# Attention scores as two full-height matmuls on stacked hi/lo operands, the forget bias in spare rows, and the mask matmul in fp32r

## The chip, the cores and the metric

The kernel runs on one core of one Trainium2 chip. The metric is device time in microseconds (us) of one launch. TensorE (PE in the profile) does the matmuls, VectorE (DVE), ScalarE (ACT) and GpSimd (POOL) the elementwise work, SyncE (SP) issues the DMAs. Each engine takes its instructions in the order of the program; semaphores tie the engines together.

## What is computed

One step of a two-layer encoder on 512 prompt frames and 64 sample frames with a cache of 256 past frames, width 1024. Layer 0 mixes by differential attention (DIFF: 8 heads with two score maps each, rotary positions), layer 1 by forgetting attention (FOX: 16 heads, a log-forget bias added to the scores); each is followed by a SwiGLU feed-forward part. The parts that matter here:

```python
def _diff_attend(q, k, v, q_pos, k_pos, lam):
    s = einsum('bqhd,bkhd->bhqk', q, k) * (DIFF_QK_DIM ** -0.5)
    p = softmax(where((k_pos // CHUNK) <= (q_pos // CHUNK), s, -inf))
    a = p[:, :, 0] - lam * p[:, :, 1]
    return einsum('bhqk,bkhe->bqhe', a, v)

def _fox_attend(q, k, v, cq, ck, q_pos, k_pos):
    s = einsum('bqhd,bkhd->bhqk', q, k) * (FOX_HEAD_DIM ** -0.5)
    s = s + cq[..., :, None] - ck[..., None, :]      # cumulated log forget values
    p = softmax(where(k_pos <= q_pos, s, -inf))
    return einsum('bhqk,bkhd->bqhd', p, v)
```

## The kernel before

Everything is held transposed, features on the 128 partitions and frames along the free axis. To keep fp32 accuracy with fp32r matmuls each operand is split into a rounded high part and the rest (hi and lo), and a product is three matmuls: hi by hi, hi by lo, lo by hi. The weights come in 200 units of 128 output features by 1024 (8 slices of 128 by 128). For each unit SP loads `w_raw`, ACT makes `w_hi` (`split`, L796), POOL makes `w_lo` (L1096), two slots alternating; `slice_` (L487) is six matmuls, three products on two halves of 288 frames.

**Groups and slots.** A mixer has 8 groups, each with two heads (DIFF: the two maps of one head) in the two halves of 64 partitions. A group projects K, Q and V (3 units, 24 slices), and each slice is a slot: in slot s of group g every engine first does what the tables `S_AT`, `T_AT`, `PVS_AT`, `PVP_AT` and the like give for slot s of the attention of group g-1, and then its work on group g. The tables order the work by hand; all waits are semaphores. The first group has no attention beside it, the second starts it one slot late, and the attention of group 7 runs beside the output projection. Groups 2 to 7 are a loop of three rounds of two.

**One score** (`score`, L525 to L546) is a query block i of 128 frames and a half h. Each group has ten, of widths 384 (four), 512, 256 and 128 (two each). It is three matmuls on 64 partitions (L537, L538, L539), in FOX a fourth on 128 (L543: `aug_l` by `aug_r`, which holds the forget bias in rows and picks the head), and a bf16 matmul of the identity by the mask (L545). The scores alternate between two banks of `sps`: score J waits until the exponential of score J-2 is done. DVE takes the row maximum (`row_max`, L1258), ACT the exponential with the row sum (`exps`, L887), DVE divides (`weigh`, L1270 to L1284), PE transposes `pr` into `tps` (`transpose_p`, L557), ACT and DVE split it (`take_p`, L903; `p_lo`, L1294). There is one `tps` buffer, so a transpose waits for the `p_lo` before it. `pv_prompt` (L600) and `pv_sample` (L590) multiply by V, whose transposes are taken by `take_v` of ACT (L868 to L874) and `v_lo` of POOL (L1105).

**K and Q of the next group.** DVE takes K from PSUM (`take_k`) in slot 8 and Q (`take_q`) in slot 16 (FOX 18). In DIFF the rotation needs the swapped halves (`swap` on ACT, L836, four copies), a product by POOL (`times_sin`, L1101) and a sum on DVE (`rotate`, L1242). Then `k_hi` (ACT, L849) and `k_lo` (DVE, L1246) run at slots 14 and 17 (FOX both 12), `q_hi` (ACT, L858) and `q_lo` (DVE, L1250) at slot 21 (FOX 20). FOX adds `aug_left` (DVE, L1328), two products. `qh`, `ql`, `kh` and `kl` have two buffers each. The first score of a group waits for all four splits. POOL's order in a DIFF group is: square of the head outputs, `v_lo`, `w_lo`, the two `times_sin`, and two more `w_lo`; ACT splits the second of these last units right behind `q_hi`.

## Time and profile before

| what | us |
|---|---|
| median of 3 runs (1628.5 to 1630.7) | 1629.31 |
| span of the profiled execution | 1627.6 |
| TensorE matmul busy | 1571.9 (97%) |
| VectorE, ScalarE, GpSimd busy | 613.6, 604.4, 605.6 (37 to 38%) |

The profiled execution has a span of 1627.6 us, 1.7 us under the median of the runs; what lies outside the span is no more than that. The span has six stages: the start and DIFF's first group to 45 us, the DIFF groups to 340, the output projection and the feed-forward part of layer 0 to 796, FOX's first group to 829, the FOX groups to 1150, and the rest of layer 1. TensorE is busy all the time by the count, but its matmuls overlap in that count, so a stage has to be read from the chain of waits and from start to start in the timeline.

### The profile page before, as it was taken

To read this page: it belongs to the slowest core of one execution; us is meant where nothing else is said; L and a number is where in the kernel's file an instruction comes from. 1 tells how busy PE (TensorE), PEld (TensorE's weight loads), DVE (VectorE), ACT (ScalarE), POOL (GpSimd) and SP (SyncE) were. 2 spreads that over 40 slices of the span, in tenths; PEclk is the share of its full clock that TensorE was granted. 3 is DMA by queue.
4 is the path that set the end of the run, shared out by engine and by line. 5 is a ranking of instruction groups with operands and counts; after the bars stand their busy time and mean duration, and the time that the engine had idled before them with its cause. 6 is when DMAs were issued, how large, how long until landed. Compare 5 with 4: busy or idle time off the path is not lost.

```text
span 1627.6 us, 29919 instructions
## 1 busy us (share of the span) xinstructions
PE 1571.9 (97%) x11071; PEld 1484.0 (91%) x11071; DVE 613.6 (38%) x1075; ACT 604.4 (37%) x1059; POOL 605.6 (37%) x292
## 2 busy tenths in 40 slices
...
DMA packets 41555, 123.76 MB, mean 76 GB/s; under 512 B 4624, under 2 KB 9232, under 8 KB 41504
## 3 DMA queue, kind: packets, MB, share of 16 engines
...
## 4 chain that ended last, share of the span: by engine, by line
PE 86%; DVE 6%; issue 3%; ACT 3%; DMA 0%; SPq 0%; POOL 0%; DVEq 0%; ACTq 0%; POOLq 0%
PE ps L487 70%; PE sps L537 3%; PE ops L600 2%; PE tps L557 2%; PE sps L543 2%; PE sps L539 2%; PE sps L538 2%; DVE qf L1242 1%; PE sps L545 1%; PE ops L590 1%; DVE acc L1200 1%; ACT qsw L836 1%; DVE qf L1215 1%; PE tps L571 1%; DVE aug_l L1328 1%
## 5 line engine op out<-in xcount | busy, mean ns | idle before, releaser
L1096 POOL TENSOR_TENSOR w_lo<-w_raw,w_hi 128x1024 fp32r<-128x1024 f32 (+1 forms) x199 | 470.9, 2367 | 851.5 <-ACT w_hi L796 851.5
L487 PE MATMUL ps<-xh,w_hi 128*128 128x288 f32 x2176 | 491.5, 308 | 20.8 <-DVE xl L1443 11.8
L487 PE MATMUL ps<-xh,w_lo 128*128 128x288 f32 x2176 | 470.0, 298 | 0.0
L487 PE MATMUL ps<-xl,w_hi 128*128 128x288 f32 x2176 | 469.7, 298 | 0.0
L796 ACT ACTIVATE w_hi<-w_raw 128x1024 fp32r<-128x1024 f32 (+1 forms) x200 | 208.3, 1042 | 451.9 <-PE ps L487 449.4
L487 PEld LDWEIGHTS ps<-xh,w_hi 128*128 128x128 f32 x2176 | 351.8, 192 | 22.9 <-issue 22.1
L487 PEld LDWEIGHTS ps<-xh,w_lo 128*128 128x128 f32 x2176 | 354.5, 191 | 0.0
L487 PEld LDWEIGHTS ps<-xl,w_hi 128*128 128x128 f32 x2176 | 354.2, 191 | 0.0
L887 ACT ACTIVATE pr<-sps,nmax 128x384 f32<-128x384 f32 (+3 forms) x160 | 86.0, 538 | 189.1 <-DVE nmax L1258 171.7
L487 PE MATMUL ps<-hh,w_lo 128*128 128x288 f32 x704 | 150.9, 295 | 0.0
L487 PE MATMUL ps<-hl,w_hi 128*128 128x288 f32 x704 | 150.8, 295 | 0.0
L487 PE MATMUL ps<-hh,w_hi 128*128 128x288 f32 x704 | 150.7, 295 | 0.0
L1215 DVE TENSOR_TENSOR uf<-ps,rs 128x576 f32<-128x576 f32 x44 | 33.3, 757 | 238.7 <-PE ps L487 238.7
L1512 DVE TENSOR_TENSOR hl<-hf,hh 128x576 f32 (+1 forms) x44 | 33.4, 758 | 228.7 <-ACT hh L1063 228.7
L1258 DVE TENSOR_REDUCE nmax<-sps 128x1 f32<-128x384 f32 (+3 forms) x160 | 80.3, 502 | 99.7 <-PE sps L545 99.2
L1209 DVE TENSOR_TENSOR xT<-ps,xT 128x576 f32<-128x576 f32 (+1 forms) x40 | 30.3, 756 | 232.0 <-PE ps L487 231.7
L487 PEld LDWEIGHTS ps<-hh,w_lo 128*128 128x128 f32 x704 | 113.8, 188 | 0.0
L487 PEld LDWEIGHTS ps<-hh,w_hi 128*128 128x128 f32 x704 | 113.5, 188 | 0.0
L487 PEld LDWEIGHTS ps<-hl,w_hi 128*128 128x128 f32 x704 | 113.5, 188 | 0.0
L1063 ACT ACTIVATE hh<-hf 128x576 f32 (+1 forms) x44 | 30.2, 686 | 178.3 <-POOL hf L1162 178.3
L537 PE MATMUL sps<-kh,qh 64*128 64x384 f32 (+3 forms) x160 | 67.1, 420 | 13.7 <-ACT qh L858 12.4
L1294 DVE TENSOR_TENSOR ptl<-tps,pth 128x512 fp32r<-128x512 f32 (+1 forms) x96 | 47.0, 489 | 50.8 <-ACT pth L903 50.6
...
## 6 DMA issues: line engine op xcount, KB each, us to landing
...
```

The costliest lines, as they stand in the source:

```text
L487: mm = nc.tensor.matmul(out[:, half, :], w[:, k, :], rhs[:, kt, half * HALF:(half + 1) * HALF], start=start and w is w_hi[slot] and rhs is ...
L537: nc.tensor.matmul(out, qh[par][b, q], kh[par][b, k], start=True, stop=False)
L538: nc.tensor.matmul(out, qh[par][b, q], kl[par][b, k], start=False, stop=False)
L539: nc.tensor.matmul(out, ql[par][b, q], kh[par][b, k], start=False, stop=False)
L543: nc.tensor.matmul(out, aug_l[h][:, q], aug_r[:, k], start=False, stop=False)
L796: nc.scalar.activation(w_hi[slot][:, 0:kts, :], w_raw[slot][:, 0:kts, :], ACT.Copy).then_inc(w_hi_done, 1)
L887: nc.scalar.activation(pr[:, slot, 0:width(i)], sps[:, jj % 2, 0:width(i)], ACT.Exp, bias=nmax[:, slot:slot + 1], accum_out=den[:, slot:sl ...
L1096: nc.gpsimd.tensor_tensor(w_lo[slot][:, 0:kts, :], w_raw[slot][:, 0:kts, :], w_hi[slot][:, 0:kts, :].bitcast(F32), ALU.subtract).then_inc( ...
L1215: tt(halves(dst), proj(n.c % 2), halves(scale), ALU.mult).then_inc(ps_read, 1)
L1258: nc.vector.tensor_reduce(nmax[:, slot:slot + 1], sps[:, jj % 2, 0:width(i)], AX_X, ALU.max, negate=True).then_inc(max_done, 1)
L1294: tt(dst, src, hi.bitcast(F32), ALU.subtract).then_inc(pt_lo, 1)
L1512: tt(at(hl, jt), hf[:], at(hh, jt).bitcast(F32), ALU.subtract).then_inc(hl_done, 1)
```

## The change

- **Scores.** `q1` holds the high part of Q of a head in both halves of the partitions, `q2` its low part in one half; `k1` holds the high part of K in one half and the low part in the other. So `q1` by `k1` is hi by hi plus hi by lo in one matmul on 128 partitions, and `q2` by `k1` the third product. In FOX the free half of `q2` holds the forget bias and the head selection (what `aug_l` was), and the free half of `k2` the other side of it, with the high part of K again in its first half. A DIFF score is two such matmuls and the mask, a FOX score too.
- **Mask.** The identity and the mask are cast once to fp32r (`cstr`), and the mask matmul reads these.
- **Splits.** `k_hi` is two ACT copies of 64 partitions, `k_lo` two DVE subtractions; `q_hi` two ACT copies; `q_lo` two DVE copies into the other half and two subtractions. FOX adds `k_hi_again`, two ACT copies behind `q_hi`. `aug_left` is again two products, on 64 partitions.
- **Buffers.** `q1`, `q2` and `k2` have one buffer where `qh` and `ql` had two; `q_hi`, `q_lo` and `k_hi_again` wait for all ten scores of the group before. `k1` has two.
- **Slots.** The first scores come a slot later: DIFF 1, 2, 4, 5, 8, 9, 12, 13, 16, 17 for 0, 1, 3, 4, 7, 8, 11, 12, 15, 16, and FOX 1, 2, 4, 6 for 0, 1, 3, 5. A `weigh` stands in the slot behind its score and moves with it.
- **Once.** The forget values are laid out with more copies in `forget`, `forget_2` and `row_kinds`.

```diff
@@ -62,7 +62,7 @@
 JOBS = {DIFF: [(i, h) for i in (4, 3, 2, 1, 0) for h in (0, 1)],
         FOX: [(i, h) for h in (0, 1) for i in (4, 3, 2, 1, 0)]}
-S_AT = {DIFF: [0, 1, 3, 4, 7, 8, 11, 12, 15, 16], FOX: [0, 1, 3, 5, 8, 10, 12, 14, 16, 18]}
+S_AT = {DIFF: [1, 2, 4, 5, 8, 9, 12, 13, 16, 17], FOX: [1, 2, 4, 6, 8, 10, 12, 14, 16, 18]}
 T_AT = {DIFF: [6, 9, 13, 17, 21], FOX: [4, 6, 8, 10, 12, 14, 17, 19, 21, 23]}
 PVS_AT = {DIFF: [9], FOX: [9, 17]}
 PVP_AT = {DIFF: [LATE], FOX: [14, LATE]}
...
@@ -182,10 +185,12 @@
             assert offset + n <= ARENA, name
             return nc.alloc_sbuf_tensor_at(name, shape, dt, offset=arena_start + offset)
-        qh = [place(f"qh{s}", [P, TQ], F32R) for s in range(2)]
-        ql = [place(f"ql{s}", [P, TQ], F32R) for s in range(2)]
-        kh = [place(f"kh{s}", [P, TK], F32R) for s in range(2)]
-        kl = [place(f"kl{s}", [P, TK], F32R) for s in range(2)]
+        q1 = place("q1", [P, 2, TQ], F32R)
+        q2 = place("q2", [P, 2, TQ], F32R)
+        k1 = [place(f"k1{s}", [P, 2, TK], F32R) for s in range(2)]
         qf = place("qf", [P, T])
         kf = place("kf", [P, TK])
         vf = place("vf", [P, TQ])
...
@@ -525,7 +532,6 @@
             def score(L, a, par, jj):
                 i, h = JOBS[L][jj]
                 J = (a + G * L) * 10 + jj
-                b = slice(64 * h, 64 * h + 64)
                 out = sps[:, jj % 2, 0:width(i)]
                 q = slice(P * i, P * i + P)
                 k = slice(SEQ, TK) if i == 4 else slice(0, width(i))
...
@@ -534,15 +540,18 @@
                 if jj == 0:
                     for s in (qh_done, ql_done, kh_done, kl_done):
                         pe.wait_ge(s, val(a + (G * L + 1)))
-                nc.tensor.matmul(out, qh[par][b, q], kh[par][b, k], start=True, stop=False)
-                nc.tensor.matmul(out, qh[par][b, q], kl[par][b, k], start=False, stop=False)
-                nc.tensor.matmul(out, ql[par][b, q], kh[par][b, k], start=False, stop=False)
+                    if L == DIFF and a.it is None and a.c == 0:
+                        pe.wait_ge(mask_done, 1)
+                nc.tensor.matmul(out, q1[:, h, q], k1[par][:, h, k], start=True, stop=False)
                 if L == FOX:
+                    if jj == 0:
+                        pe.wait_ge(k2_done, val(a + 1))
                     pe.wait_ge(aug_l_done, val(a * 2 + (h + 1)))
-                    nc.tensor.matmul(out, aug_l[h][:, q], aug_r[:, k], start=False, stop=False)
+                    nc.tensor.matmul(out, q2[:, h, q], k2[:, h, k], start=False, stop=False)
+                else:
+                    nc.tensor.matmul(out, q2[:, h, q], k1[par][:, h, k], start=False, stop=False)
                 d = 0 if i == 4 else i
-                nc.tensor.matmul(sps[:, jj % 2, P * d:P * d + P], ident16, mask[L], start=False, stop=True
+                nc.tensor.matmul(sps[:, jj % 2, P * d:P * d + P], ident_r, mask[L], start=False, stop=True
                                  ).then_inc(s_done, 1)
             def transpose_p(L, a, par, tt):
...
@@ -839,23 +848,33 @@
             def k_hi(L, g, par):
                 act.wait_ge(kpast_loaded, val((g + (G * L + 1)) * 16))
-                act.wait_ge(pads_zero, val(6 * (L + 1)))
+                act.wait_ge(pads_zero, val(4 * (L + 1) + 2))
                 if some((g + (G * L - 1)) * 10):
                     act.wait_ge(s_done, val((g + (G * L - 1)) * 10))
                 if L == DIFF:
                     act.wait_ge(rope_done, val(g * 2 + 1))
                 else:
                     act.wait_ge(ps_read, val(g * 3 + (N_LAYER * L + 1)))
-                nc.scalar.activation(kh[par][:], kf[:], ACT.Copy).then_inc(kh_done, 1)
-            def q_hi(L, g, par):
+                nc.scalar.activation(k1[par][0:64, 0, :], kf[0:64, :], ACT.Copy)
+                nc.scalar.activation(k1[par][64:128, 1, :], kf[64:128, :], ACT.Copy).then_inc(kh_done, 1)
+            def k_hi_again(g, par):
+                act.wait_ge(kh_done, val(g + (G + 1)))
+                act.wait_ge(s_done, val((g + G) * 10))
+                nc.scalar.activation(k2[0:64, 0, :], k1[par][0:64, 0, :].bitcast(F32), ACT.Copy)
+                nc.scalar.activation(k2[64:128, 1, :], k1[par][64:128, 1, :].bitcast(F32), ACT.Copy
+                                     ).then_inc(k2_done, 1)
+            def q_hi(L, g):
                 if L == DIFF:
                     act.wait_ge(rope_done, val(g * 2 + 2))
                 else:
                     act.wait_ge(ps_read, val(g * 3 + (N_LAYER * L + 2)))
-                if some((g + (G * L - 1)) * 10):
-                    act.wait_ge(s_done, val((g + (G * L - 1)) * 10))
-                nc.scalar.activation(qh[par][:, 0:T], qf[:], ACT.Copy, scale=QK_SCALE).then_inc(qh_done, 1)
+                if some((g + G * L) * 10):
+                    act.wait_ge(s_done, val((g + G * L) * 10))
+                nc.scalar.activation(q1[0:64, 0, 0:T], qf[0:64, :], ACT.Copy, scale=QK_SCALE)
+                nc.scalar.activation(q1[64:128, 1, 0:T], qf[64:128, :], ACT.Copy, scale=QK_SCALE).then_inc(qh_done, 1)
             def take_v(L, a):
...
@@ -991,7 +1010,9 @@
                     if slot == LEAD_AT[L]:
                         lead(u + 2)
                     if slot == Q_AT[L]:
-                        q_hi(L, g, par)
+                        q_hi(L, g)
+                        if L == FOX:
+                            k_hi_again(g, par)
                 lead(u + 3)
             def forget():
...
@@ -1243,12 +1280,20 @@
             def k_lo(L, g, par):
                 dve.wait_ge(kh_done, val(g + (G * L + 1)))
-                tt(kl[par][:], kf[:], kh[par][:].bitcast(F32), ALU.subtract).then_inc(kl_done, 1)
-            def q_lo(L, g, par):
+                tt(k1[par][64:128, 0, :], kf[0:64, :], k1[par][0:64, 0, :].bitcast(F32), ALU.subtract)
+                tt(k1[par][0:64, 1, :], kf[64:128, :], k1[par][64:128, 1, :].bitcast(F32), ALU.subtract
+                   ).then_inc(kl_done, 1)
+            def q_lo(L, g):
                 dve.wait_ge(qh_done, val(g + (G * L + 1)))
-                stt(ql[par][:, 0:T], qf[:], QK_SCALE, qh[par][:, 0:T].bitcast(F32), ALU.mult, ALU.subtract
-                    ).then_inc(ql_done, 1)
+                if some((g + G * L) * 10):
+                    dve.wait_ge(s_done, val((g + G * L) * 10))
+                nc.vector.tensor_copy(q1[64:128, 0, 0:T], q1[0:64, 0, 0:T].bitcast(F32))
+                nc.vector.tensor_copy(q1[0:64, 1, 0:T], q1[64:128, 1, 0:T].bitcast(F32))
+                for h in range(2):
+                    b = slice(64 * h, 64 * h + 64)
+                    low = stt(q2[b, h, 0:T], qf[b, :], QK_SCALE, q1[b, h, 0:T].bitcast(F32), ALU.mult, ALU.subtract)
+                low.then_inc(ql_done, 1)
             def row_max(L, a, par, jj):
                 i, h = JOBS[L][jj]
...
@@ -1325,7 +1370,8 @@
                 for h in range(2):
                     if later(g):
                         dve.wait_ge(s_done, val((g + (G - 1)) * 10 + 5 * (h + 1)))
-                    nc.vector.tensor_scalar(aug_l[h][:], aug_m[:], column(head_sel, g * 2 + h), None, ALU.mult
+                    e = slice(64 * (1 - h), 64 * (1 - h) + 64)
+                    nc.vector.tensor_scalar(q2[e, h, :], aug_m[e, :], column_rows(sel, e, g * 2 + h), None, ALU.mult
                                             ).then_inc(aug_l_done, 1)
             def attention(L, a, par, slot, first=False):
```

DVE's queue in a DIFF group, from slot 16 to 23. `nmax` is the row maximum, `pr` what `weigh` scales, `ptl` the split of a transpose, `kl` or `k_52` the low part of K, `q_49` the new `q1`, `q_50` the new `q2`. First before:

```order
L1258 TENSOR_REDUCE nmax<-sps 128x1
L1214 REGISTER_ALU
L1215 TENSOR_TENSOR qf<-ps,cosr 128x576
L1270 RECIPROCAL rden<-den 128x2
L1271 REGISTER_ALU
L1272 TENSOR_TENSOR nlr<-rden,nlam 128x1
L1273 TENSOR_SCALAR pr<-pr,rden 128x128
L1277 SCALAR_TENSOR_TENSOR pr<-pr,nlr 128x128
L1294 TENSOR_TENSOR ptl<-tps,pth 128x2x128
L1245 REGISTER_ALU
L1246 TENSOR_TENSOR kl_56<-kf,kh_54 128x896
L1294 TENSOR_TENSOR ptl<-tps,pth 128x128
```

And now, the same place up to the first copy of Q:

```order
L1303 TENSOR_REDUCE nmax<-sps 128x1
L1339 TENSOR_TENSOR ptl<-tps,pth 128x2x128
L1282 REGISTER_ALU
L1283 TENSOR_TENSOR k_52<-kf,k_52 64x896
L1284 TENSOR_TENSOR k_52<-kf,k_52 64x896
L1315 RECIPROCAL rden<-den 128x2
L1316 REGISTER_ALU
L1317 TENSOR_TENSOR nlr<-rden,nlam 128x1
L1318 TENSOR_SCALAR pr<-pr,rden 128x128
L1322 SCALAR_TENSOR_TENSOR pr<-pr,nlr 128x128
L1339 TENSOR_TENSOR ptl<-tps,pth 128x128
```

The last `weigh` of the group stood ahead of the subtraction of K and now stands behind both of them. Behind these rows come, in both, the rotation of Q and its low part; that piece before:

```order
L1242 TENSOR_TENSOR qf<-qf,qsw 128x576
L1250 SCALAR_TENSOR_TENSOR ql_52<-qf,qh_50 128x576
L1214 REGISTER_ALU
L1215 TENSOR_TENSOR vf<-ps,rs 128x576
L1469 REGISTER_ALU
```

and now:

```order
L1279 TENSOR_TENSOR qf<-qf,qsw 128x576
L1291 CAST q_49<-q_49 64x576
L1292 CAST q_49<-q_49 64x576
L1295 SCALAR_TENSOR_TENSOR q_50<-qf,q_49 64x576 x2
L1251 REGISTER_ALU
L1252 TENSOR_TENSOR vf<-ps,rs 128x576
```

Four instructions stand where one stood. On TensorE, at the boundary between two DIFF groups, the last `pv_prompt` matmul was followed by the first score of the group:

```order
L600 MATMUL ops<-pth,vl 128x128
L533 ISA
L536 REGISTER_ALU
L537 MATMUL sps<-kh_54,qh_50 128x384
L538 MATMUL sps<-kl_56,qh_50 128x384
L539 MATMUL sps<-kh_54,ql_52 128x384
L545 MATMUL sps<-csth 128x128
```

and now a slice of K of the next group stands between them:

```order
L609 MATMUL ops<-pth,vl 128x128
L500 ISA
L507 REGISTER_ALU
L509 ISA
L494 MATMUL ps<-xh,w_hi 128x288 x2
L494 MATMUL ps<-xl,w_hi 128x288 x2
L494 MATMUL ps<-xh,w_lo 128x288 x2
L539 ISA
L542 REGISTER_ALU
L545 MATMUL sps<-k_52,q_49 128x384
L552 MATMUL sps<-k_52,q_50 128x384
L554 MATMUL sps<-cstr 128x128
```

## Rows read from the trace of the kernel before

**Rows 1.** The page, shares of the chain that ended last, by engine.

```profile
PE 86%; DVE 6%; issue 3%; ACT 3%; DMA 0%; SPq 0%; POOL 0%; DVEq 0%; ACTq 0%; POOLq 0%
```

**Rows 2.** Timeline (start, us, engine, line, ...) of TensorE around a 384 wide DIFF score.

```profile
239.26 0.43 PE L487 MATMUL ps<-xh,w_lo 128*128 128x288 f32 x2
...
240.38 0.51 PE L487 MATMUL ps<-xh,w_hi 128*128 128x288 f32 x2
240.73 0.43 PE L487 MATMUL ps<-xl,w_hi 128*128 128x288 f32 x2
240.99 0.43 PE L487 MATMUL ps<-xh,w_lo 128*128 128x288 f32 x2
```

**Rows 3.** Timeline of TensorE, full-height fp32r matmuls in a row.

```profile
260.29 0.34 PE L600 MATMUL ops<-pth,vh 128*128 128x384 f32 x1
260.46 0.34 PE L600 MATMUL ops<-ptl,vh 128*128 128x384 f32 x1
...
261.22 0.28 PE L600 MATMUL ops<-ptl,vh 128*128 128x128 f32 x1
261.34 0.27 PE L600 MATMUL ops<-pth,vl 128*128 128x128 f32 x1
```

**Rows 4.** Timeline of TensorE around a 384 wide FOX score.

```profile
1036.77 0.43 PE L487 MATMUL ps<-xh,w_lo 128*128 128x288 f32 x2
...
1038.18 0.50 PE L487 MATMUL ps<-xh,w_hi 128*128 128x288 f32 x2
```

**Rows 5.** Timeline of TensorE, the first scores of the second and the seventh DIFF attention.

```profile
83.30 0.41 PE L537 MATMUL sps<-kh,qh 64*128 64x384 f32 x1 [2.10 <-ACT qh L858]
...
263.14 0.42 PE L537 MATMUL sps<-kh,qh 64*128 64x384 f32 x1 [1.53 <-ACT qh L858]
```

**Rows 6.** Timeline of all engines, chosen lines of the end of a DIFF group.

```profile
286.65 0.95 ACT L849 ACTIVATE kh<-kf 128x896 fp32r<-128x896 f32 x1 [1.77 <-DVE kf L1242]
...
290.82 1.30 ACT L836 ACTIVATE qsw<-ps 32x576 f32<-32x576 f32 x2
291.17 1.08 DVE L1246 TENSOR_TENSOR kl<-kf,kh 128x896 fp32r<-128x896 f32 x1
292.20 1.45 POOL L1101 TENSOR_TENSOR qsw<-qsw,sinr 128x576 f32<-128x576 f32 x1 [7.67 <-ACT qsw L836]
293.59 2.40 POOL L1096 TENSOR_TENSOR w_lo<-w_raw,w_hi 128x1024 fp32r<-128x1024 f32 x1
293.75 2.86 DVE L1242 TENSOR_TENSOR qf<-qf,qsw 128x576 f32<-128x576 f32 x1
296.64 0.68 ACT L858 ACTIVATE qh<-qf 128x576 fp32r<-128x576 f32 x1 [3.13 <-DVE qf L1242]
297.36 0.76 DVE L1250 SCALAR_TENSOR_TENSOR ql<-qf,qh 128x576 fp32r<-128x576 f32 x1 [0.75 <-ACT qh L858]
298.32 0.41 PE L537 MATMUL sps<-kh,qh 64*128 64x384 f32 x1 [1.64 <-ACT qh L858]
298.35 2.38 POOL L1096 TENSOR_TENSOR w_lo<-w_raw,w_hi 128x1024 fp32r<-128x1024 f32 x1 [2.35 <-ACT w_hi L796]
```

**Rows 7.** Timeline of VectorE and GpSimd in FOX's first group.

```profile
823.52 2.60 POOL L1096 TENSOR_TENSOR w_lo<-w_raw,w_hi 128x1024 fp32r<-128x1024 f32 x1 [17.85 <-ACT w_hi L796]
823.89 2.71 DVE L1405 TENSOR_SCALAR aug_r<-cumh 32x896 fp32r<-32x896 f32 x1
826.63 1.08 DVE L1407 TENSOR_TENSOR aug_r<-cumh,cum 32x896 fp32r<-32x896 f32 x1
```

**Rows 8.** Timeline of VectorE and TensorE, the ends of two FOX groups.

```profile
1026.25 0.76 DVE L1250 SCALAR_TENSOR_TENSOR ql<-qf,qh 128x576 fp32r<-128x576 f32 x1
...
1064.39 1.14 DVE L1283 TENSOR_SCALAR pr<-pr,rden 128x128 f32<-128x128 f32 x1
...
1066.26 0.76 DVE L1250 SCALAR_TENSOR_TENSOR ql<-qf,qh 128x576 fp32r<-128x576 f32 x1
...
1068.42 0.30 PE L557 MATMUL tps<-cstf,pr 128*128 128x128 f32 x1 [0.28 <-DVE ptl L1294]
```

More of the change, by code:

```diff
@@ L213, in encoder @@
         aug_m = place("aug_m", [P, TQ])
-        aug_r = place("aug_r", [P, TK], F32R)
-        aug_l = [place(f"aug_l{h}", [P, TQ], F32R) for h in range(2)]
+        k2 = place("k2", [P, 2, TK], F32R)
         holder["at"] = pt_at
@@ L228, in encoder @@
         upper = place("upper", [P, SEQ])
+        aug_t = place("aug_t", [P, TK])
         holder["at"] = 0
@@ L328, in encoder @@
         f_step = sem("f_step")
[L329 removed]
+        mask_done = sem("mask_done")
+        kind_step = sem("kind_step")
+        k2_done = sem("k2_done")
         f_exp = sem("f_exp")
@@ L1189, in column, with column_rows @@
                 return tile[:, bass.ds(n.v(), 1)]
+            def column_rows(tile, rows, n):
+                if n.it is None or n.k == 0:
+                    return tile[rows, n.c:n.c + 1]
+                return tile[rows, bass.ds(n.v(), 1)]
             def prep(i, n):
```

72 lines of the change are left out of this document (51 added, 21 removed).

## Prediction

> **What bounds the kernel now.** I read the page's chain first. 86% of it is TensorE, 6% VectorE, 3% ScalarE [rows 1]: a kernel bound by TensorE, in which time taken off the matmuls should come back one for one. The change edits only the two attention stages, so next I read those in the timeline. There the picture is finer. In each DIFF group TensorE stands still for 1.5 to 2.1 us before the first score and waits for the high and low parts of Q [rows 5, 6]. From the first score of the second attention, 83.30, to that of the eighth, 298.32, six periods pass: 35.84 us each [rows 5, 6]. In FOX the period is 40.0 us (from one low part of Q at 1026.25 to the next at 1066.26), and TensorE waits just 0.28 us, for a split in VectorE's queue [rows 8]. So behind TensorE stands a second chain, a relay of VectorE, ScalarE and GpSimd, less than 2 us behind it. What is shortened on TensorE counts only until that relay is the bound, and the change makes the relay longer.
>
> **What TensorE saves.** A DIFF score of width 384: the pair of slice matmuls ahead starts at 239.26, the pair behind at 240.38. Less 0.26 for the pair itself that is 0.86, and the first pair behind takes 0.35 for 0.26 (240.38, 240.73, 240.99), so 0.95 in all [rows 2]. Full-height matmuls in a row follow each other after 0.17 at width 384 and after 0.12 at 128 [rows 3]. The new score is two of 384 and the fp32r mask of 128: 0.17 + 0.17 + 0.12 = 0.46, and up to 0.09 more if the pair behind still pays. It saves 0.40 to 0.49. For FOX the same reading gives 1.41 - 0.26 + 0.09 = 1.24 before [rows 4] and 0.46 to 0.55 after, 0.69 to 0.78 saved. Other widths scale the streamed part; I take 0.41 as mean of the ten DIFF scores and 0.68 as mean of the FOX ones: 4.1 and 6.8 us for a group, 8 x 10.9 = 87 us for the kernel. This is the ceiling.
>
> No row shows an fp32r mask. 128 columns of fp32r take 0.12 [rows 3], a dearer form four times that, 0.5, would halve the DIFF saving; I take 0.12, since the row is the same type and shape.
>
> The Trainium skill ("TensorEngine Tiling (Array Packing)", Key Properties) says that a change of the tiling mode drains TensorE. By that rule the excess of a 64-row score over its stream goes away entirely, which is the lower of the two prices above; no run here shows yet which part of it the height makes.
>
> **What the splits cost.** An ACT or DVE instruction is priced by its columns, not its partitions: a subtraction of 896 columns takes 1.08 on 32 partitions [rows 7] and 1.08 on 128 [rows 6], and two ACT copies of 576 columns on 32 partitions take 1.30, one on 128 takes 0.68 [rows 6]. So halving the height halves nothing. `k_hi` goes from 0.95 to 1.9, `k_lo` from 1.08 to 2.15, `q_hi` from 0.68 to 1.35. `q_lo` goes from 0.76 to two copies and two subtractions. A copy of 576 columns has no row here. It costs 0.76 at most, like a subtraction of as many columns, and 0.3 at least, half of that less the start; I take 0.45. So `q_lo` is 2 x 0.45 + 2 x 0.76 = 2.4 (2.1 to 3.0). `k_hi_again` adds 1.9 on ScalarE in FOX, and is hidden: behind it waits the take of a transpose whose VectorE half is queued behind the longer `q_lo` and `aug_left` anyway.
>
> **A lock between VectorE and GpSimd.** GpSimd's product at 823.52 holds off the VectorE instruction at 823.89 until it is done: 2.71 us on 896 columns of a single source [rows 7]. The rotation of Q, which alone should take the 0.76 of a subtraction of as many columns, starts behind GpSimd's `w_lo` of 293.59 and takes 2.86 [rows 6]. The rule from the rows: whoever has the port keeps it for the instruction, and one who waits gets it at the end. Every VectorE instruction that I add has this form, and each border between two of them is a place where GpSimd steps in.
>
> The Trainium skill ("SBUF — State Buffer", Who interferes with whom) gives the same lock and adds that ScalarE never waits for it. Were the copies of `q_lo` put on ScalarE, they would wait for no lock by this; the sum here is not touched.
>
> **A DIFF group, by hand.** Zero is the first score, at slot 1. The Q swap ended at 292.12, or 28.98 after the first score of that attention at 263.14 [rows 5, 6]. The relay up to there gains from the shorter scores between, seven of them, and pays 0.95 for `k_hi`; bounds are 26.9 (all seven, 2.9, less 0.95, and the later first slots for nothing) and 29.9 (no gain). I take 27.6. From there, in the order of VectorE's queue after the change:
> - the first half of `k_lo` runs until about 27.8; GpSimd's product with the sine has been waiting and takes the port: 27.8 to 29.25; second half of `k_lo` to 30.3;
> - GpSimd's `w_lo`, ready, takes 2.4 to 32.7, and the small products of `weigh`, which now stand behind `k_lo`, wait for it; they are done at 33.4. TensorE reaches the transpose of slot 21 at about 26.5 and waits 7 us for them;
> - transpose, its two splits and the rotation (0.76, GpSimd is free): 35.05. `q_hi`: 36.4;
> - two copies: 37.3; first subtraction: 38.05. Meanwhile ScalarE has split the next weight (1.05), so GpSimd waits since 37.45, as 298.35 follows 296.64 + 0.68 [rows 6], and takes the port to 40.4. Second subtraction: 41.15. First score: 41.25.
>
> TensorE itself, from 33.5: three slices 2.5, `pv_prompt` 2.05, one slice 0.8, 38.9. So the slice moved ahead of the first score hides nothing that counts. The period is 41.25 for 35.84: +5.4, in seven periods +38 us.
>
> **A FOX group.** Here the splits of K stand back to back at slot 12, +0.95 and +1.07 on VectorE's queue. The shorter scores ahead of them have bought about 1.8 by then, and the wait for GpSimd at the last `weigh` (1064.39, 1.14 for 128 columns, where 576 take 0.76 [rows 8]) pins what is left: I have `q_lo` start where it did, 34.8 after the first score (+0 to +0.5). Then `q_lo` +1.6, which moves VectorE's split behind it and with that the last transpose (1068.42, which already waited for it [rows 8]), its own split, and `pv_prompt`. Behind that a slice, 0.8, now stands ahead of the first score. +1.6 + 0.8 + 0.1 = +2.5, in seven periods +17 us. TensorE would need 33.2, it waits 9.
>
> **What happens once.** First DIFF score: `k_hi` +0.95, `q_hi` and `q_lo` with the lock +4.7, the cast of the mask +0.4: +6. FOX's first group: five ACT copies for two (+0.7), forget rows over all 128 partitions (+1.2), `q_lo` +1.6, more waits for the port: +4. The eighth attention of each mixer has no K and Q beside it and is bound by TensorE: -3.5 and -4.5. Together +2.
>
> **Sum.** 1629.3 + 38 + 17 + 2 = 1686. The profiled execution is 1627.6 long, 1.7 under the median, and all terms are differences. 1687.
>
> **Rivals.**
> - *No collisions with GpSimd in DIFF.* If GpSimd's two products miss the borders, `weigh` is done at 29.7, the rotation waits as before (to 32.4), `q_hi` and `q_lo` end at 36.1, the period is 36.2: +0.4. With FOX as above: 1629 + 3 + 17 + 2 = 1651. For it: the borders are some tenths wide. Against: GpSimd is ready in each case before the second instruction starts.
> - *TensorE stays the bound* (faster). Then the relay has the slack that the chain of waits suggests: -87, + 7 x 2 for the longer splits of Q at the DIFF boundary, + 6 once: 1562. For it speaks [rows 1]; against it that both group ends already show TensorE waiting [rows 6, 8]. It decides at the slot 21 transpose: if that one doesn't wait, this rival holds. A milder form, where the relay gives half, is near 1600.
> - *FOX gains, DIFF loses.* If `q_lo` in FOX starts 3 us earlier than I have it, FOX is at -0.5 a group and the sum is 1665.
>
> **How the numbers follow.** Forecast (1660 to 1712) 0.52; no collisions, or FOX even (1632 to 1660) 0.20; near the old time (1605 to 1632) 0.07; TensorE bound (1550 to 1605) 0.17; above 1712, by a clock that falls in the long waits, 0.04. The range 1605 to 1712 holds 0.79. About 0.2% is what a measurement of this kernel can tell from no change. Slower 0.78, same 0.03, faster 0.19.
>
> **What would show it.** Right: the spacing from first score matmul to the mask's slice about 0.46 at width 384; the DIFF period near 41 and the FOX period near 42.5; TensorE idle before the slot 21 transpose for 6 to 7 us, put down to VectorE's `pr`; one of the two subtractions into `q2` at 3 us; TensorE's busy share down to nine tenths or less. Wrong: DIFF periods near 32, or FOX periods near 34, with TensorE's chain unbroken, would say that my relay is too long; a mask matmul near 0.5 would say that the saving was too high.

## The result, and the profile after

| | us |
|---|---|
| before, median of 4 runs (1628.5 to 1630.7) | 1629.49 |
| changed, median of 4 runs (1664.35 to 1665.82) | 1664.48 |
| ratio, 95% interval | 1.0209, 1.0189 to 1.0228 |
| span of the profiled execution, before and changed | 1627.6 and 1662.6 |

The changed kernel is slower by 2.1%, 35 us. Its page, busy times and the shares of the chain that ended last (the second line answers to [rows 1]):

```profile
PE 1503.8 (90%) x10831; PEld 1468.2 (88%) x10831; DVE 671.1 (40%) x1144; ACT 637.5 (38%) x1110; POOL 611.1 (37%) x292
PE 67%; DVE 15%; issue 10%; ACT 7%; ACTq 1%; DVEq 0%; DMA 0%; SPq 0%
```

TensorE is busy 90% of a longer span, for 97%, and holds 67% of the chain, for 86%. The matmuls did get shorter; something else took the time. Where, is read from the distance between the first scores of two attentions, which I call a period. From the second of the eight first scores of a mixer to the last there are six periods. One line of the windows view for DIFF, one for FOX, first of the changed kernel, then of the kernel before:

```profile
core 0: us, PE busy (x) PEld busy (x) DVE busy (x) ACT busy (x) POOL busy (x), PEclk, DMA share, GB/s
88.36:324.02 235.66, 189.94 (x1285) 181.25 (x1285) 154.76 (x295) 141.50 (x294) 83.87 (x42) 0.91 0.19 62
902.20:1152.16 249.96, 204.19 (x1449) 191.36 (x1447) 165.21 (x343) 125.63 (x288) 54.77 (x24) 0.99 0.19 59
```

```profile
83.30:298.32 215.02, 205.76 (x1344) 179.17 (x1345) 138.79 (x271) 134.91 (x284) 80.49 (x42) 0.98 0.21 68
871.77:1111.31 239.54, 237.59 (x1567) 204.81 (x1566) 145.01 (x318) 107.54 (x264) 54.83 (x25) 1.00 0.20 61
```

DIFF: 235.66 for 215.02, so 39.28 a period for 35.84. FOX: 249.96 for 239.54, so 41.66 for 39.92. The granted clock in DIFF is 0.91 for 0.98: more time at the lower of its two levels, 1.2 GHz.

A score of width 384 on TensorE, which answers to [rows 2]:

```profile
255.73 0.34 PE L545 MATMUL sps<-k,q 128*128 128x384 f32 x1
255.91 0.34 PE L552 MATMUL sps<-k,q 128*128 128x384 f32 x1
256.08 0.22 PE L554 MATMUL sps<-cstr 128*128 128x128 f32 x1
256.14 0.48 PE L494 MATMUL ps<-xh,w_hi 128*128 128x288 f32 x2
256.45 0.42 PE L494 MATMUL ps<-xl,w_hi 128*128 128x288 f32 x2
```

Two matmuls of 0.17 or 0.18, the mask 0.06, and 0.05 more for the first slice pair behind it (0.31 for 0.26): 0.46 for 0.95.

The end of a DIFF group, which answers to [rows 6]. VectorE: the two halves of `k_lo`, the product `nlr` of the last `weigh`, and the two subtractions of `q_lo` (one row):

```profile
271.36 1.08 DVE L1283 TENSOR_TENSOR k<-kf,k 64x896 fp32r<-64x896 f32 x1
272.46 2.20 DVE L1284 TENSOR_TENSOR k<-kf,k 64x896 fp32r<-64x896 f32 x1
...
274.89 1.99 DVE L1317 TENSOR_TENSOR nlr<-rden,nlam 128x1 f32<-128x1 f32 x1
...
281.74 1.52 DVE L1295 SCALAR_TENSOR_TENSOR q<-qf,q 64x576 fp32r<-64x576 f32 x2
```

GpSimd beside it:

```profile
272.27 1.44 POOL L1133 TENSOR_TENSOR qsw<-qsw,sinr 128x576 f32<-128x576 f32 x1 [7.54 <-ACT qsw L845]
273.67 3.19 POOL L1128 TENSOR_TENSOR w_lo<-w_raw,w_hi 128x1024 fp32r<-128x1024 f32 x1
282.93 2.58 POOL L1128 TENSOR_TENSOR w_lo<-w_raw,w_hi 128x1024 fp32r<-128x1024 f32 x1 [6.07 <-ACT w_hi L805]
```

ScalarE, the split that this last `w_lo` waits for:

```profile
281.80 1.06 ACT L805 ACTIVATE w_hi<-w_raw 128x1024 fp32r<-128x1024 f32 x1 [1.02 <-PE ps L494]
```

And TensorE: the slot 21 transpose, two slice pairs behind it and the first score:

```profile
277.58 0.48 PE L566 MATMUL tps<-cstf,pr 128*128 128x128 f32 x1 [6.42 <-DVE pr L1322]
...
278.34 0.68 PE L494 MATMUL ps<-xl,w_hi 128*128 128x288 f32 x2
278.82 0.68 PE L494 MATMUL ps<-xh,w_lo 128*128 128x288 f32 x2
...
284.29 0.33 PE L545 MATMUL sps<-k,q 128*128 128x384 f32 x1
```

The second half of `k_lo` takes 2.20 for 1.08, since GpSimd's product at 272.27 has the port; `w_lo` waits in turn and then holds up `nlr`, 1.99 for 0.16. TensorE waits 6.42 us for the last `pr`. After that wait slice pairs start 0.48 apart for 0.26 (278.34, 278.82), until 280.74: the granted clock is 0.5. By the windows view each of the six periods has one such stretch of 6.8 us at 1.2 GHz, here from 274.0, where the kernel before had 3.4 us in every second group.

The end of a FOX group, VectorE and TensorE, which answers to [rows 8]:

```profile
1022.14 0.41 DVE L1339 TENSOR_TENSOR ptl<-tps,pth 128x256 fp32r<-128x256 f32 x1
1022.70 0.30 PE L566 MATMUL tps<-cstf,pr 128*128 128x128 f32 x1 [2.10 <-DVE ptl L1339]
...
1026.56 0.33 PE L545 MATMUL sps<-k,q 128*128 128x384 f32 x1
```

The split at 1022.14 stands behind `q_lo` (2.4 with its copies) and `aug_left`, and the transpose waits 2.10 for it, where it waited 0.28. The three rows of slice pairs from 1025.71 on now stand ahead of the first score.

### The profile page after: what moved, and what is told of

Same layout as the page of the kernel before. It is cut to its first block, busy times and chain, and to the rows that moved or that the text cites. A ratio compares the mean times of both kernels' runs of the same rounds, so it can differ in the third digit from the quotient of the medians.

```text
span 1662.6 us, 29590 instructions
## 1 busy us (share of the span) xinstructions
PE 1503.8 (90%) x10831; PEld 1468.2 (88%) x10831; DVE 671.1 (40%) x1144; ACT 637.5 (38%) x1110; POOL 611.1 (37%) x292
## 4 chain that ended last, share of the span: by engine, by line
PE 67%; DVE 15%; issue 10%; ACT 7%; ACTq 1%; DVEq 0%; DMA 0%; SPq 0%
PE ps L494 60%; DVE nmax L1303 3%; PE ops L609 2%; ACT pr L906 2%; DVE k L1284 1%; ACT pth L922 1%; DVE nlr L1317 1%; DVE ptl L1339 1%; DVE pr L1328 1%; PE sps L545 1%; DVE acc L1237 1%; DVE pr L1322 1%; DVE xT L1246 1%; PE tps L566 1%; DVE q L1295 1%
## 5 line engine op out<-in xcount | busy, mean ns | idle before, releaser
L494 PE MATMUL ps<-xh,w_hi 128*128 128x288 f32 x2176 | 490.0, 307 | 21.6 <-DVE xl L1508 11.7
L494 PE MATMUL ps<-xh,w_lo 128*128 128x288 f32 x2176 | 474.4, 300 | 0.0
L494 PE MATMUL ps<-xl,w_hi 128*128 128x288 f32 x2176 | 474.0, 300 | 0.0
L494 PEld LDWEIGHTS ps<-xh,w_hi 128*128 128x128 f32 x2176 | 356.4, 194 | 24.5 <-issue 23.2
L494 PEld LDWEIGHTS ps<-xh,w_lo 128*128 128x128 f32 x2176 | 358.5, 193 | 0.0
L494 PEld LDWEIGHTS ps<-xl,w_hi 128*128 128x128 f32 x2176 | 358.3, 193 | 0.0
L566 PE MATMUL tps<-cstf,pr 128*128 128x128 f32 x312 | 58.1, 287 | 107.1 <-DVE pr L1322 53.2
L494 PE MATMUL ps<-hh,w_lo 128*128 128x288 f32 x704 | 151.1, 295 | 0.0
L494 PE MATMUL ps<-hh,w_hi 128*128 128x288 f32 x704 | 151.1, 295 | 0.0
L494 PE MATMUL ps<-hl,w_hi 128*128 128x288 f32 x704 | 151.0, 295 | 0.0
L566 PEld LDWEIGHTS tps<-cstf,pr 128*128 128x128 f32 x312 | 34.5, 142 | 120.5 <-DVE pr L1322 56.4
L1252 DVE TENSOR_TENSOR uf<-ps,rs 128x576 f32<-128x576 f32 x44 | 33.4, 758 | 238.6 <-PE ps L494 238.6
L1580 DVE TENSOR_TENSOR hl<-hf,hh 128x576 f32 (+1 forms) x44 | 33.4, 759 | 228.8 <-ACT hh L1095 228.8
L494 PEld LDWEIGHTS ps<-hh,w_hi 128*128 128x128 f32 x704 | 112.9, 188 | 0.0
L494 PEld LDWEIGHTS ps<-hh,w_lo 128*128 128x128 f32 x704 | 112.8, 188 | 0.0
L494 PEld LDWEIGHTS ps<-hl,w_hi 128*128 128x128 f32 x704 | 112.7, 188 | 0.0
L1303 DVE TENSOR_REDUCE nmax<-sps 128x1 f32<-128x384 f32 (+3 forms) x160 | 78.8, 498 | 43.7 <-PE sps L554 43.4
```

The costliest lines, as they stand in the source:

```text
L494: mm = nc.tensor.matmul(out[:, half, :], w[:, k, :], rhs[:, kt, half * HALF:(half + 1) * HALF], start=start and w is w_hi[slot] and rhs is ...
L566: mm = nc.tensor.transpose(tps[:, b, :], pr[:, slot, P * b:P * b + P], ident)
L1252: tt(halves(dst), proj(n.c % 2), halves(scale), ALU.mult).then_inc(ps_read, 1)
L1303: nc.vector.tensor_reduce(nmax[:, slot:slot + 1], sps[:, jj % 2, 0:width(i)], AX_X, ALU.max, negate=True).then_inc(max_done, 1)
L1580: tt(at(hl, jt), hf[:], at(hh, jt).bitcast(F32), ALU.subtract).then_inc(hl_done, 1)
```

## Experiments

Periods of each kernel, as means of six (us). "Kernel" says on which of the two it is built. The runs were taken in three batches, each with the kernel before beside it: 1629.5 for the first four, e1_mask to e4_klo18, 1630.1 up to e9_mask16, 1630.8 for the last three. The ratios are to the kernel before of the same batch.

| run | kernel | time | DIFF | FOX |
|---|---|---|---|---|
| before | | 1629.5 | 35.84 | 39.92 |
| changed | | 1664.5 | 39.28 | 41.66 |
| e1_mask | before | 1643.9 | 37.50 | 39.89 |
| e2_splits | before | 1727.9 | 44.39 | 44.80 |
| e3_scores | before | 1581.2 | 33.93 | 36.71 |
| e4_klo18 | changed | 1675.0 | 40.74 | 41.92 |
| e5_half_wlo | changed | 1654.7 | 37.97 | 41.67 |
| e6_fox_slots | changed | 1662.1 | 39.38 | 41.26 |
| e8_reordered | changed | 1623.3 | 35.28 | 40.86 |
| e9_mask16 | changed | 1666.4 | 39.29 | 41.72 |
| e10_reordered | changed | 1600.1 | 32.91 | 39.39 |
| e11_before_lead | before | 1619.0 | 34.74 | 39.93 |
| e12_lead | changed | 1655.4 | 37.68 | 41.70 |

### The parts of the change apart, on the kernel before

**Scores alone.**

```diff
-nc.tensor.matmul(out, qh[par][b, q], kh[par][b, k], ...)
-nc.tensor.matmul(out, qh[par][b, q], kl[par][b, k], ...)
-nc.tensor.matmul(out, ql[par][b, q], kh[par][b, k], ...)
+nc.tensor.matmul(out, qh[par][:, q], kh[par][:, k], ...)
+if L == DIFF:
+    nc.tensor.matmul(out, ql[par][:, q], kl[par][:, k], ...)
```

(and the mask in fp32r, as below)

> The kernel before with only the cheaper scores: two fp32r matmuls on 128 partitions and the fp32r mask, on the operands as they lie in the kernel before. The product it computes is another one (it sums over both heads, and leaves out the low part of Q in FOX); splits and slots are those of before. My theory (the relay of the DIFF boundary keeps the seven scores ahead of the Q swap, 2.9 of 4.1, FOX about half of its 6.8, since its transposes wait for splits): DIFF period 32.7 to 34, FOX period 35 to 37.5, time 1565 to 1590. Rival A (TensorE bounds): DIFF 31.7, FOX 33.2, 1542. Rival B (the relay bounds in full): DIFF above 35, FOX above 39, 1615 or more.

1581.2 us, ratio 0.970 (0.967 to 0.973). DIFF 33.93, FOX 36.71: the relay keeps 2.2 of 4.1 us in DIFF and 3.6 of 6.8 in FOX. Both rivals are out. So the cheaper scores are worth 48 us, not 87, as long as nothing is added to the relay. In DIFF not all that is lost is the relay's: the first of the six periods, with no stretch at 1.2 GHz in it, is 32.6, the others, with 3.4 us of it each, are 34.2. The kernel before has 35.0 without and 36.6 with one, in turn. Like for like the relay keeps 1.7 of the 4.1, and the rest goes to more frequent half-clock stretches.

**Splits alone.**

```diff
-tt(kl[par][:], kf[:], kh[par][:].bitcast(F32), ALU.subtract).then_inc(kl_done, 1)
+tt(kl[par][0:64, :], kf[0:64, :], kh[par][0:64, :].bitcast(F32), ALU.subtract)
+tt(kl[par][64:128, :], kf[64:128, :], kh[par][64:128, :].bitcast(F32), ALU.subtract).then_inc(kl_done, 1)
```

(and so for `k_hi`, `q_hi` and `q_lo`, this with its two copies)

> The kernel before with the longer splits of the change alone: k_hi, k_lo and q_hi as two instructions of 64 partitions, q_lo as two copies and two subtractions of 64 partitions (the copies go into the buffer of Q's low part that is free). Scores, mask and slots are those of before; the output is the same. FOX's second copy of K's high part is left out. My theory (the relay is the bound, so what is added to it counts): DIFF period 39.5 to 42, FOX period 41.5 to 43, time 1670 to 1695. Rival (TensorE bounds, splits are hidden): all periods within 0.5 of before, 1629 to 1640.

1727.9 us, ratio 1.059 (1.056 to 1.062): +98 us, above the expected 1670 to 1695 (+41 to +66), +8.5 a DIFF period and +4.9 a FOX one. The rival is out. In DIFF the collision that I had forecast for `q_lo` is there, two subtractions in 3.57 for 1.52, with GpSimd's `w_lo` between them. TensorE waits 6.3 us ahead of each first score, and around that wait it is at 1.2 GHz for 10.2 us a group by the windows view; what this adds to the 8.5 no run separates.

```profile
265.36 3.57 DVE L1259 SCALAR_TENSOR_TENSOR ql<-qf,qh 64x576 fp32r<-64x576 f32 x2
265.55 2.76 POOL L1098 TENSOR_TENSOR w_lo<-w_raw,w_hi 128x1024 fp32r<-128x1024 f32 x1 [3.18 <-ACT w_hi L796]
```

Together the two parts alone give -48 and +98, +50; the whole change gives +35. Per FOX period they add up, +4.9 and -3.2 for the +1.7 of the whole; per DIFF period they don't, +8.5 and -1.9 for +3.4.

**Mask alone.**

```diff
-nc.tensor.matmul(..., ident16, mask[L], ...)
+nc.tensor.matmul(..., ident_r, mask[L], ...)
```

> The kernel before with one part of the change alone: identity and mask cast once to fp32r, the mask matmul reads them. In the trace of before the bf16 mask starts 0.26 behind the third 384 wide matmul of a DIFF score (its stream takes 0.17) and 0.28 behind the fourth of a FOX score; in the trace after, the fp32r mask starts 0.17 to 0.18 behind and the next slice 0.06 behind it. My theory (a change of operand type costs about 0.1 in FOX, and in DIFF the same 0.1 is paid anyway, since there the mask matmul also changes from 64 rows to 128; the relay takes back most): DIFF period 35.6 to 35.8, FOX period 39.2 to 39.7, time 1622 to 1629. Rival (the type of the mask is a large part of what a score cost, one for one on the end): 0.15 to 0.2 for each of 160 scores, 1597 to 1605.

1643.9 us, ratio 1.0078 (1.0057 to 1.0100): slower, outside both expectations (the profiled execution, from which the periods are, has a span of 1635.9, and of the longer ones no trace shows where their time lies). TensorE around the mask, from the last score matmul on (L549 is the mask):

```profile
205.78 0.33 PE L543 MATMUL sps<-kh,ql 64*128 64x384 f32 x1
206.04 0.33 PE L549 MATMUL sps<-cstr 128*128 128x128 f32 x1
206.21 0.48 PE L489 MATMUL ps<-xh,w_hi 128*128 128x288 f32 x2
206.53 0.43 PE L489 MATMUL ps<-xl,w_hi 128*128 128x288 f32 x2
```

From the third score matmul to the second slice pair 0.75, for 0.65 before (240.08 to 240.73, [rows 2] has the end of it): +0.10 a score in DIFF, 1.0 a period. In FOX, where the matmul ahead has 128 rows as well, nothing. The rest is clock. TensorE waits the same 1.53 us ahead of a first score in both kernels; behind it, by the windows view (columns as above), the kernel before and this one:

```profile
228.00:229.00 1.00, 1.00 (x6) 0.56 (x4) 0.07 (x1) 0.67 (x2) 1.00 (x1) 0.87 0.00 0
229.00:230.00 1.00, 1.00 (x5) 0.88 (x5) 0.55 (x1) 0.00 (x0) 1.00 (x2) 0.50 0.00 0
232.00:233.00 1.00, 1.00 (x8) 0.84 (x7) 0.16 (x1) 0.77 (x3) 0.00 (x0) 0.92 0.87 341
```

```profile
230.00:231.00 1.00, 1.00 (x6) 0.90 (x6) 0.54 (x1) 0.00 (x0) 1.00 (x1) 0.71 0.04 12
236.00:237.00 1.00, 1.00 (x6) 1.00 (x6) 0.26 (x1) 0.77 (x2) 0.00 (x0) 0.50 0.06 23
237.00:238.00 1.00, 1.00 (x6) 0.69 (x4) 0.00 (x0) 0.90 (x1) 0.00 (x0) 0.87 0.00 0
```

At 1.2 GHz for some 3.4 us before (228.7 to 232.2), for some 6.8 with the fp32r mask (230.4 to 237.3): if half of each is lost, 1.7 us more, in every second group. The periods say the same: 39.0 and 36.0 in turn, for 36.6 and 35.0. Why the stretch is longer isn't settled.

**The other way round**, bf16 mask on the changed kernel:

> The changed kernel with the bf16 identity and mask of before. With three heights equal, only the type of the mask matmul changes. From the mask alone on the kernel before (DIFF +0.10 a score in fp32r, FOX 0.0, where the matmul ahead has 128 rows like here): theory, 0.0 to 0.1 a score dearer than fp32r here, time 1664 to 1672. Rival (bf16 is cheaper here too, 0.1 a score): 1652 to 1660.

1666.4 us, ratio to before 1.0228 (1.0210 to 1.0245), the same as the changed kernel within the intervals; a 384 wide score is dearer by 0.02 on TensorE (0.74 from its first matmul to the second slice pair, for 0.72). With all matmuls at 128 rows the type hardly matters. In the DIFF scores of the four kernels the mask starts 0.26 behind a 384 wide matmul of 64 rows (before, e1_mask) and 0.17 or 0.18 behind one of 128 rows (changed, e9_mask16), whichever type it has. So a change of height costs 0.09, and the first fp32r matmul behind one holds up the next by another 0.1 (0.28 from the first score matmul to the second, 239.62 to 239.90 before, for 0.17). The bf16 mask doesn't: the slice starts 0.04 behind it in both kernels that have it, but 0.17 behind e1_mask's fp32r mask, for 0.06 in the changed kernel. That is where the 0.10 a score of e1_mask lies. The changed kernel has no change of height left, and pays neither. The Trainium skill ("TensorEngine Tiling (Array Packing)", Key Properties) says that a change of mode drains the array; these four agree.

### The stall at slot 21, on the changed kernel

```diff
-K_LO_AT = {DIFF: 17, FOX: 12}
+K_LO_AT = {DIFF: 18, FOX: 12}
```

> The changed kernel with one number other: the low part of K of DIFF at slot 18 for 17, so that the last weigh of the group stands ahead of it again. TensorE then waits for the slot 21 transpose 1 to 2 us for 6.4. My theory (that wait is only where the relay shows; behind it GpSimd's w_lo and the two halves of k_lo still stand ahead of the rotation): the rotation comes 0 to 2 us earlier, DIFF period 37.5 to 39.3 for 39.27, time 1650 to 1664. Rival (the wait of TensorE counts one for one, since after it the 6.7 us up to the first score are all TensorE's): DIFF period 34 to 35, time 1630 to 1635.

1675.0 us, ratio to before 1.0267 (1.0237 to 1.0296), slower than the changed kernel by 10 us. Chosen rows of VectorE, ScalarE and GpSimd:

```profile
238.35 2.38 DVE L1283 TENSOR_TENSOR k<-kf,k 64x896 fp32r<-64x896 f32 x1
240.74 3.14 DVE L1284 TENSOR_TENSOR k<-kf,k 64x896 fp32r<-64x896 f32 x1
...
246.30 1.06 ACT L805 ACTIVATE w_hi<-w_raw 128x1024 fp32r<-128x1024 f32 x1
247.24 3.59 DVE L1295 SCALAR_TENSOR_TENSOR q<-qf,q 64x576 fp32r<-64x576 f32 x2
247.43 2.78 POOL L1128 TENSOR_TENSOR w_lo<-w_raw,w_hi 128x1024 fp32r<-128x1024 f32 x1 [4.50 <-ACT w_hi L805]
```

TensorE waits 1.12 for 6.42 at this transpose (238.37 in its timeline), and the time is longer. Both halves of `k_lo` now meet GpSimd (2.38 and 3.14 for 1.08 each), the rotation comes 1.0 later (244.12, 34.1 behind the first score, for 33.1), and `q_lo` takes 3.59: TensorE, no longer stalled, frees the weight buffer sooner, so the next `w_hi` and its `w_lo` come in time to block `q_lo`. The rival is out, and my theory, which had the rotation earlier and no period longer, has the sign wrong: I hadn't carried it that far. The stall was a symptom, and it even kept GpSimd away from `q_lo`.

```diff
-lead(u + 2)
+lead(u + 2, KT // 2 if L == DIFF and not alone else KT)
```

(GpSimd's `w_lo` of one unit a group on half the columns)

> The changed kernel with GpSimd's w_lo of half as many columns for one unit of each DIFF group, the one that is ready when the second half of k_lo is (its second half keeps the low parts of an older unit, so the output is another one). It tests the lock alone. In the changed kernel that w_lo takes 3.19 us from 273.67, and the product nlr of weigh 1.99 behind it for 0.16; the slot 21 transpose follows at 277.58. Theory (weigh waits for GpSimd's port, and all behind it is the relay): nlr takes 0.8, the transpose, the rotation and the first score come 1.2 us earlier, DIFF period 38.0 to 38.3 for 39.27, time 1654 to 1657. Second theory (what the stall of TensorE protects is lost): the next w_hi split and its w_lo come earlier against q_lo and collide with it, DIFF period above 40, time above 1668. Rival without a lock: no change.

1654.7 us, ratio to before 1.0155 (1.0138 to 1.0172), DIFF 37.97. VectorE and TensorE:

```profile
231.32 0.91 DVE L1317 TENSOR_TENSOR nlr<-rden,nlam 128x1 f32<-128x1 f32 x1
232.93 0.48 PE L566 MATMUL tps<-cstf,pr 128*128 128x128 f32 x1 [5.33 <-DVE pr L1322]
```

`nlr` 0.91 for 1.99 and the transpose, counted from the first score, 1.2 earlier; all behind it moves by as much. The lock is shown as a cause.

```diff
-LEAD_AT = {DIFF: 18, FOX: 17}
+LEAD_AT = {DIFF: 21, FOX: 17}
```

(the `w_hi` split that this `w_lo` waits for, three slots later)

> The changed kernel with that one number alone. The w_lo that blocked nlr of weigh for 1.99 us is not ready then. Theory: k_lo's second half still waits for the product with the sine (1.4), weigh ends 1.5 us earlier, the first score 1.3 to 1.9 earlier: DIFF period 37.3 to 38 for 39.27, time 1651 to 1656. Rival (the w_lo, later, meets the subtractions of q_lo): DIFF 39 or more, 1662 or more.

1655.4 us, ratio to before 1.0155 (1.0137 to 1.0172), DIFF 37.68. The time is as expected: `nlr` isn't blocked. Of the rival a little is true: the first copy of `q_lo` is blocked, 1.28 for 0.45, by the same `w_lo`; the subtractions aren't.

**FOX's slots**, S_AT of FOX as before:

> The changed kernel with FOX's score slots of before (0, 1, 3, 5 for 1, 2, 4, 6). It tests the term of 0.8 us for the slice that now stands ahead of FOX's first score. Theory: Q's low part is there 1.5 us before TensorE has done pv_prompt, so the first score comes 0.8 us earlier: FOX period 40.7 to 41.3 for 41.6 (mean 42.0), time 1657 to 1661. Rival (the relay takes it back, since the transposes wait for splits anyway): within 1 us of 1664.

1662.1 us, ratio to before 1.0198 (1.0181 to 1.0215); undisturbed periods 40.9 and 40.4 for 41.6 and 41.2: the slice costs 0.7 a group. The time lies 1.1 us above what I expected, since in the total only 2.4 of the 5 us show: two of the six periods are longer than their neighbours (43.1 with two and 41.8 with one stretch of 3.4 us at 1.2 GHz) for one (43.4), and the first DIFF score came 1.2 us later, which no row explains.

### The cheaper scores with the splits in another order

`k_lo` of DIFF moves between `row_max` and `p_lo` of slot 17; in FOX `k_hi_again`, `aug_left` and the first scores move, as the expectation says; and

```diff
-nc.vector.tensor_copy(q1[64:128, 0, 0:T], q1[0:64, 0, 0:T].bitcast(F32))
-nc.vector.tensor_copy(q1[0:64, 1, 0:T], q1[64:128, 1, 0:T].bitcast(F32))
+nc.scalar.activation(q1[64:128, 0, 0:T], qf[0:64, :], ACT.Copy, scale=QK_SCALE)
+nc.scalar.activation(q1[0:64, 1, 0:T], qf[64:128, :], ACT.Copy, scale=QK_SCALE).then_inc(q_twice, 1)
```

> The changed kernel with its splits in another order and on another engine, to see whether the cheaper scores can be kept: the two copies of q_lo are two more ACT copies behind q_hi (from qf, with a semaphore of their own); in DIFF k_lo stands between the row maximum of slot 17 and the split of the slot 17 transpose, where VectorE waited 2.35 us and GpSimd is idle; in FOX k_hi_again is at slot 23, aug_left's two products at slots 13 and 19 ahead of q_lo, and the first scores at the slots of before. Theory (relay and lock): no DVE instruction of k_lo meets GpSimd, weigh is done at 27 us of the group, the rotation waits for one w_lo and is done at 31.4, the first score comes at 34 to 35; FOX 39 to 39.8; time 1610 to 1622, below the kernel before. Rival (the added instructions cost wherever they stand, 8 us a group as in the splits alone): above 1650.

1623.3 us, ratio to before 0.9957 (0.9940 to 0.9974). Chosen rows of VectorE and GpSimd:

```profile
210.25 1.09 DVE L1288 TENSOR_TENSOR k<-kf,k 64x896 fp32r<-64x896 f32 x1
...
214.23 2.40 POOL L1131 TENSOR_TENSOR w_lo<-w_raw,w_hi 128x1024 fp32r<-128x1024 f32 x1
214.39 2.85 DVE L1283 TENSOR_TENSOR qf<-qf,qsw 128x576 f32<-128x576 f32 x1
```

`k_lo` meets nobody. The rotation does (2.85 for 0.76), as it did before the change. The time is 1.3 us above what I expected, a DIFF period 0.3, a FOX one 1.1. In FOX the slot 14 transpose now waits up to 1.73 us for VectorE, and behind three of its seven waits TensorE is at 1.2 GHz for 6.8 us (975.2, 1057.1, 1098.1); that `k_lo` and the early `aug_left` cause the wait is argued from their place in the queue.

```diff
-LEAD_AT = {DIFF: 18, FOX: 17}
+LEAD_AT = {DIFF: 21, FOX: 17}
...
-k_lo(L, g, par)
+k_lo(L, g, par, (0,) if L == FOX and not alone else (0, 1))
+if slot == 15 and L == FOX and not alone:
+    k_lo(L, g, par, (1,))
```

(FOX's `aug_left`, `q_lo` and the two further ScalarE copies move too)

> The reordered kernel one step further. DIFF: the w_hi split of slot 18 goes behind the take of the slot 21 transpose, so that GpSimd's w_lo is not ready when the product with the sine ends, and the rotation does not wait for it (in the reordered kernel it took 2.85 for 0.76). FOX: the second half of k_lo at slot 15 for 12, aug_left at 16 and 20, q_lo behind the split of the slot 23 transpose, the two further ACT copies of q_hi behind the takes of slots 21 and 23. Theory: rotation 2 us earlier, of which q_lo gives back 0.7 to that same w_lo: DIFF 33.3 to 33.8 for 34.8; FOX 39.2 to 39.8 for 40.9, without the half-clock stretch that followed the wait of 1.72 at slot 14; time 1600 to 1610. Rival (w_lo, later now, is what the first slice waits for, or collides with both subtractions): DIFF above 34.8, time above 1618.

1600.1 us, ratio 0.9807 (0.9792 to 0.9823): faster than both kernels. Chosen rows of VectorE, GpSimd, ScalarE and TensorE:

```profile
239.91 0.76 DVE L1290 TENSOR_TENSOR qf<-qf,qsw 128x576 f32<-128x576 f32 x1 [0.46 <-POOL qsw L1143]
240.24 2.69 POOL L1138 TENSOR_TENSOR w_lo<-w_raw,w_hi 128x1024 fp32r<-128x1024 f32 x1 [0.36 <-ACT w_hi L806]
240.71 0.69 ACT L877 ACTIVATE q<-qf 64x576 fp32r<-64x576 f32 x1 [0.63 <-DVE qf L1290]
...
242.12 2.19 DVE L1306 SCALAR_TENSOR_TENSOR q<-qf,q 64x576 fp32r<-64x576 f32 x2 [1.45 <-ACT q L878]
244.52 0.41 PE L546 MATMUL sps<-k,q 128*128 128x384 f32 x1 [0.34 <-issue]
```

The rotation runs alone, in 0.76. `q_lo` pays 0.7 of that back, the first score waits 0.34, and the granted clock is 1.00 over all six periods of either mixer. The ScalarE copies beside `w_lo` take the 0.68 or 0.69 that they always take: the Trainium skill ("SBUF — State Buffer", Who interferes with whom) says that ScalarE never waits for the shared port, and the row at 240.71 agrees.

How much of it is the order alone? That one number on the kernel before:

> The kernel before with that one number alone (the w_hi split of slot 18 of DIFF behind the take of the slot 21 transpose): how much of a faster time is the order, and how much the cheaper scores. Theory: the rotation ends 2 us earlier, but q_lo then waits for the w_lo that the rotation no longer waits for; first score 0.6 us earlier, TensorE waits 0.9 for 1.5: DIFF period 34.8 to 35.4 for 35.84, time 1622 to 1626. Rival (it takes the whole wait of 1.5 away, and the half-clock stretch with it): DIFF 34.0 to 34.4, 1614 to 1619.

1619.0 us, ratio 0.9926 (0.9912 to 0.9939). It gives more than I expected, through the clock. TensorE's wait fell from 1.53 to 0.73 (220.96 in its timeline), near the 0.9 of my theory and not to nothing as the rival had it; but from the third attention on no stretch at 1.2 GHz is left, as the rival said. Five periods are 34.2. So of the 31 us of the last kernel (1630.8 to 1600.1, on one chip) 12 can be had without the change of the scores. The other 19 came with the changed scores and the further moves together; what those moves alone would give the kernel before wasn't tried.

## Why the prediction was right, point by point

Forecast 1687, range 1605 to 1712, measured 1664.5: the way and the mechanism are right, the size is 22 us too large (+58 for +35). Two errors in DIFF, of opposite sign, make that difference smaller than it could be: the relay is 3.4 us a period shorter than I had it, and a clock term that I didn't have takes part of it back.

- **TensorE's saving.** 0.46 to 0.55 was forecast for the new score, 0.46 is there. That it fits to the hundredth is luck: the mask starts 0.06 ahead of what follows, not 0.12, and the first slice pair behind it pays 0.05. (My aside on a dearer mask was wrong in its sum: at 0.5 it would have taken nearly all of the 0.41 that a DIFF score saves, not half.)
- **The splits by columns.** Right: on 64 partitions `k_lo` takes 1.08 for a half that GpSimd doesn't meet, `k_hi` 0.95, `q_hi` 0.68, a copy 0.45.
- **The order of ports up to the rotation.** Right, step by step, and about 1.2 us too late: weigh done at 32.0 of the group (277.53 less the first score at 245.51) for 33.4, rotation 33.9 for 35.05, copies 36.2 for 37.3. The Q swap had gained more than the 1.4 I took: it ended at 26.7, just below my lower bound of 26.9, from 29.0. TensorE's wait, 6 to 7 forecast, is 6.42, put down to `pr`.
- **The collision in `q_lo`, the step that failed.** The forecast gave GpSimd the port between the two subtractions, 2.4 us. They took 1.52. GpSimd's `w_lo` started at 282.93, when only 0.3 us of them were left, since its `w_hi` waited for TensorE to free the buffer (281.80, [1.02 <-PE ps L494]), and TensorE had been stalled. I had let ScalarE split that weight right behind `q_hi`, as in the trace of before. Where TensorE isn't stalled, as in the runs e2_splits and e4_klo18, the collision comes (3.57 and 3.59).
- **"The slice moved ahead hides nothing."** Wrong as well. `q_lo` was done at 283.26, the first score started at 284.29: TensorE was last, with 6.7 us from the transpose for the 5.4 I had, two of its slices at 1.2 GHz. In every second group it is three slices and some of `pv_prompt`: in the group before, `q_lo` was done at 243.44 and the first score started at 245.51. So the half clock behind the long wait costs 1.0 and 2.1 us in turn, an estimate from these rows, since at full clock `q_lo` would have been last. My sum had no such term; I had left the clock to the range above 1712. Relay and clock together: 39.3 for 41.25 a period.
- **FOX.** +1.7 for +2.5. `q_lo` started 33.7 behind the first score (1018.71 less 984.97), 1.0 earlier than before; I had pinned it. Its own +1.7 and the slice, 0.7 by the run on FOX's slots, were right. These make +1.4; the last 0.3 is one period of 43.4, which has two stretches of 3.4 us at 1.2 GHz where its neighbours have none.
- **Once.** First DIFF score +4.1 for +6 (49.12 for 45.06), FOX's first group +5.4 for +4, the two last attentions -1.7 and -5.9 for -3.5 and -4.5: +1.9 for +2, right only in the sum.
- **The sum.** Seven periods of DIFF +21.6 (38 forecast), seven of FOX +11.5 (17), once +1.9 (2): 35.0.
- **Rivals.** TensorE as the bound fell at the point named for it, the transpose of slot 21. The case without collisions was half right: `weigh` was held up, `q_lo` wasn't. The rival of FOX gaining and DIFF losing named 1665, which is what was measured, but by chance: it had FOX at -0.5 a period, and FOX lost 1.7.
- **Signs.** Of those that I named as right, the 0.46, the wait of 6 to 7 us and the busy share are there. The periods are 39.3 and 41.7 for "near 41" and "near 42.5", and no subtraction into `q2` took 3 us.
